# Convolution taps that read PSUM directly, three projection banks, and one bank for transposes, in an SSD scan stage

## The chip, the cores and the metric

The kernel runs on one core of a Trainium2 chip. Five engines work side by side, each through its own list of instructions in order, and meet through semaphores: TensorE (PE; its weight loads are PEld), VectorE (DVE), ScalarE (ACT), GpSimd (POOL) and SyncE (SP), which issues the DMA loads. TensorE writes its results into eight PSUM banks of 512 float32 columns. The metric is the device time of one execution in microseconds; lower is better.

## What is computed

A model of two layers over 256 latent tokens and 256 context tokens of width 1024, in float32. The first layer mixes by Fourier groups and attention and has a dense SwiGLU; the second has a bidirectional Mamba-2 SSD mixer and a mixture of eight experts, two per token. The change lies in the SSD mixer alone. Cut to what matters:

```python
proj = h @ w_in                                  # z, x, B, C, dt
xbc = silu(dwconv(xBC, conv_w, conv_b))          # 5 taps over the tokens, centred, zero ahead and behind
a_cum = cumsum(dt * A)                           # within chunks of 128 tokens, per direction
states = einsum('bcqgn,bcqgh,bcqghp->bcghpn', B, decay_end, xdt)
cb = einsum('bcign,bcjgn->bcijg', C, B)          # masked to a triangle
y = einsum('bcijg,bcijgh,bcjghp->bcighp', cb, decay, xdt) + C . prev . exp(a_cum)
gy = rms_norm((y_f + flip(y_b) + d_skip * x) * silu(z))     # per group of 512 channels
out = gy @ w_out
```

## The kernel before

The scan stage runs from about 655 to 930 us of the profiled execution. The 2048 channels are in four groups `g`; a group is ten slots `k`. In a slot every engine does a piece of `scan(g, k)` and beside it a piece of `project(g + 1, k)`, so the next group is projected while this one is scanned; `project(0, k)` has ten slots of its own ahead of that. Each engine's order is written out by hand in the functions printed below; waits are counts on semaphores.

In `project`, TensorE multiplies a chunk of 128 channels by all tokens (L1368 to L1370: each product as three partial ones of high and low parts; 24 matmuls of 512 columns for an x chunk). Slots 0 to 3 bring four x chunks, 4 and 5 the B and C chunks, 6 to 9 the z chunks of the group being scanned (from the second scan on). Chunks alternate between banks 0 and 1. ScalarE then runs `conv_in`: the middle tap with its bias into `cacc` (L2258), and a copy of the chunk with two zero columns at either end into `cpad` (L2260), which frees the bank (`pr_copy`). VectorE's `conv` adds the four side taps from `cpad` (L3057; each adds one shifted, scaled copy to `cacc`; the last increments `cv_acc`). ScalarE's `conv_out` applies SiLU (L2271, `cv_out`), TensorE's `to_tok(g, i)` transposes the chunk to token rows (L1389, banks 4 and 5 in turn, slots 5 to 9), and ScalarE's `tok` copies it out (L2276, `tr_copy`). `cb` is the C-B product (L1413, bank 4, slot 9), masked on VectorE (L3085, `cb_m`).

In `scan(g, k)`, unit `q` is a pair of heads in one direction. `bc(g, q)` spreads the cumulated decays over the partitions (L1425, banks 2 and 3). VectorE's `seg` subtracts them (L3100), ScalarE's `ce_` and `m_` take exponentials (L2342, L2350), GpSimd multiplies by C (L959), VectorE's `mul` by the masked C-B product (L3108), and `yy(g, q)` multiplies by x and by the state (L1465). `yy(g, k - 2)` is the last thing in TensorE's slot `k`; `seg(g, q)` waits for `yy(g, q - 2)`. `state_ctx` and `state_lat` (L1432, slots 1 and 3) make the states in bank 4; GpSimd prepares their input (L945). The high halves of the weights are cast on GpSimd (L926), the low halves made on VectorE (L2678).

After a group's scan, VectorE's `gated` adds the skip and multiplies by the gate (L3129, L3134), ScalarE squares (L2377), TensorE sums over channels against ones in `late(g, 2)` (L1543, bank 5), and ScalarE's `late(g, 3)` copies the sums out (L2380, `gn_copy`). `norm_ab` and `norm_lo` (L3062 to L3069) finish the normalised group for the output projection. `fill` and `late_fill` (L1010) are matmuls on constants into a spare bank, put where TensorE has nothing else to do.

Of the kernel before, what the change touches and what calls it, by code (L numbers as in the profile page):

```python
# [227 lines left out]
def build(nc, A, out):  # L228
    es = ExitStack()
    with es:  # L230
# [137 lines left out]
        cpad = [s0.take(2 * 260).rearrange("p (s n) -> p s n", s=2) for _ in range(2)]  # L368
# [546 lines left out]
        def _(pool):  # L915
# [81 lines left out]
        def _(pe):  # L997
# [355 lines left out]
            def proj(kind, g, i, h):  # L1353
# [6 lines left out]
                for c in range(2):  # L1360
                    if h == 0 and n > 0:
                        pe.wait_ge(pr_copy, 2 * n - 1 + c)
                    w = 512 if kind == "x" or (kind == "bc" and c == 0) else SEQ
                    o = bank[c][:, 0:w]
# [10 lines left out]
            def to_tok(g, i):  # L1375

                pe.wait_ge(cv_out, 6 * g + i + 1)
                if g * 5 + i > 1:
                    pe.wait_ge(tr_copy, g * 5 + max(i - 1, 0))
                if i == 1 and g > 0:  # L1380
                    pe.wait_ge(st_done, g * NEV)
                if i == 0 and g > 1:
                    pe.wait_ge(gn_copy, g - 1)
                if i == 0 and g == 0:
                    pe.wait_ge(zs_done, 1)
                for b in range(NBLK):
                    src = bT[:, b * P:(b + 1) * P] if i == CONV_B else \
                        xs[:, g % 2 if b in LAT else 2, i, (b % 2) * P:(b % 2 + 1) * P]
                    m = pe.transpose(bank[5 - i % 2][:, b * P:(b + 1) * P], src, ident)  # L1389
# [17 lines left out]
            def cb(g):  # L1407
                pe.wait_ge(cv_out, 6 * g + 6)
                pe.wait_ge(tr_copy, 5 * g + 4)
                if g > 0:  # L1410
                    pe.wait_ge(st_done, g * NEV)
                for b in range(2):
                    m = mm(bank[4][:, b * P:(b + 1) * P], bT[:, b * P:(b + 1) * P],  # L1413
# [4 lines left out]
            def bc(g, q):  # L1418
# [70 lines left out]
            def project(g, k):  # L1489
# [14 lines left out]
                if k == 9 and g == 0:  # L1504
                    fill(bank[2][:, 0:256], 3)
                if k >= 5:
                    to_tok(g, k - 5)
                if k == 9:
                    if g == 0:
                        fill(bank[2][:, 0:256], 3)  # L1510
                    cb(g)

            def late_fill(g, n):

                pe.wait_ge(*((pr_copy, 12) if g == 0 else (gn_copy, N_GROUPS - 1)))
                fill(bank[0][:, 0:256] if g == 0 else bank[5][:, 256:512], n)
# [33 lines left out]
            fill(bank[2][:, 0:256], 4)  # L1550
# [57 lines left out]
            fill(bank[2][:, 0:256], 4)  # L1608
# [339 lines left out]
        def _(act):  # L1948
# [294 lines left out]
            def conv_in(g, i):  # L2243
# [29 lines left out]
            def tok(g, i):  # L2273
                act.wait_ge(tr_t, 5 * g + i + 1)
                dst = btok[g % 2][:, :, :] if i == CONV_B else xtok[g % 2][:, :, i * P:(i + 1) * P]
                A_(dst, v3(bank[5 - i % 2][:, :], NBLK), ACT.Copy).then_inc(tr_copy, 1)  # L2276

            def zs(g, i):
                u = ssd_at[("z", g, i)]
                for c in range(2):  # L2280
# [4 lines left out]
                    A_(gy[:, 4 * g + 2 * i + c, :], bank[c][:, 0:SEQ], ACT.Copy).then_inc(pr_copy, 1)  # L2285
# [87 lines left out]
            def late(g, k):  # L2373
# [299 lines left out]
        def _(dve):  # L2673
# [366 lines left out]
            def conv(g, i):  # L3040
# [5 lines left out]
                o = v3(cacc[n % 2][:, 0:ns * SEQ], ns)  # L3046

                def tap(t):
                    a = V_CONVW + t * 24 + ch
                    return cpad[n % 2][:, 0:ns, t:t + SEQ], cols[:, a:a + 1]  # L3050
# [449 lines left out]
```

## Time and profile before

| | |
|---|---|
| median of 3 runs | 1866.86 us (1866.38 to 1867.4) |
| the profiled execution | 1866.04 us, span 1864.1 us, 1.94 us around it |
| mean granted TensorE clock | 0.993 |
| busy share of the span | PE 97%, DVE 61%, ACT 48%, POOL 7% |
| DMA | 498.21 MB, mean 267 GB/s |
| `bc` of groups 0, 1, 2, 3 starts at | 698.76, 765.49, 832.47, 899.39 us |

The busy shares are means over very different stages: attention and the dense layer, the scan, and a long stretch of expert weights at the end. What the scan stage is worth must be read in its own windows, which the last row gives as bounds of the four scans (66.73, 66.98 and 66.92 us for the first three). Most of TensorE's projection rows are single matmuls that follow each other every 0.23 us (512 columns) or 0.12 us (256 columns).

### The profile page before, as it was taken

The numbers are of one execution on the slowest core, as the hardware profiler recorded it, in microseconds if no ns is written. First come the engines' busy times: TensorE is split into PE (matmuls) and PEld (weight loads), VectorE is DVE, ScalarE is ACT, GpSimd is POOL, SyncE is SP. The second block draws the span as 40 slices with busy tenths as digits, with TensorE's granted clock in tenths as the row PEclk, the third lists the DMA queues.
The fourth block names the chain that finished last, engine by engine and source line by source line (L and its number), as shares of the span: only waits on it lengthen the run. The fifth ranks groups of instructions, "written<-read, shape, count | busy, mean of one in ns | idle before, by whom it ended". The sixth has DMA issues, their size and how long they took to land.

```text
span 1864.1 us, 25616 instructions
## 1 busy us (share of the span) xinstructions
PE 1799.0 (97%) x10135; PEld 1319.2 (71%) x10136; DVE 1144.9 (61%) x1453; ACT 893.3 (48%) x1410; POOL 138.3 (7%) x107
## 2 busy tenths in 40 slices
PE   6989999999999999899999999999999999999997
PEld 5976788888888877677788566665666666655563
DVE  3266476765657787698867665555555565545544
ACT  3335573222246645465666455455454454444433
POOL 1000000000000124444510000000000000000000
PEclk9999999999999999999999999999999999999999
DMA  9456215656355532022249999999999999999995
GB/s 355 145 204 250 91 46 181 209 197 202 137 196 188 164 93 68 26 89 68 91 163 375 368 390 405 409 412 413 412 405 412 412 413 410 408 412 412 412 407 240
DMA packets 182457, 498.21 MB, mean 267 GB/s; under 512 B 10347, under 2 KB 62907, under 8 KB 167995
## 3 DMA queue, kind: packets, MB, share of 16 engines
q1 hardware_dynamic: 181760, 495.93, 70.5%
q8 instruction: 83, 1.36, 0.3%
q10 hardware_dynamic: 571, 0.57, 0.1%
q14 instruction: 43, 0.35, 0.1%
HBM read 495.42 MB, written 1.05 MB: 266 GB/s over the span
## 4 chain that ended last, share of the span: by engine, by line
PE 75%; DVE 9%; DMA 5%; SPq 4%; ACT 3%; issue 2%; POOL 1%; ACTq 0%; DVEq 0%; POOLq 0%
PE bank L1003 12%; PE bank L1004 11%; PE bank L1005 11%; PE bank L1693 9%; PE bank L1685 4%; PE bank L1268 4%; PE bank L1270 4%; PE bank L1269 4%; DMA raw<-in_moe_gu_w_dram 3%; DVE ar L3057 3%; SPq L853 2%; SPq L848 1%; DVE lo L2678 1%; PE bank L1368 1%; PE bank L1369 1%
## 5 line engine op out<-in xcount | busy, mean ns | idle before, releaser
L2697 DVE TENSOR_TENSOR lo<-raw,hi 128x1024 fp32r<-128x1024 f32 x182 | 216.3, 1221 | 171.4 <-ACT hi L1987 169.8
L2678 DVE TENSOR_TENSOR lo<-raw,hi 128x1024 fp32r<-128x1024 f32 x172 | 213.5, 1247 | 145.8 <-ACT hi L1967 142.4
L1967 ACT ACTIVATE hi<-raw 128x1024 fp32r<-128x1024 f32 x130 | 137.2, 1061 | 260.1 <-PE bank L1270 172.7
L1987 ACT ACTIVATE hi<-raw 128x1024 fp32r<-128x1024 f32 x182 | 186.4, 1056 | 149.2 <-DMA raw<-in_moe_gu_w_dram 56.2
L1003 PE MATMUL bank<-hi,xg_t 128*128 128x512 f32 x448 | 182.5, 407 | 2.8 <-DVE lo L2697 1.2
L1004 PE MATMUL bank<-lo,xg_t 128*128 128x512 f32 x448 | 175.2, 391 | 0.0
L1005 PE MATMUL bank<-hi,xg_t 128*128 128x512 f32 x448 | 174.9, 390 | 0.0
L2697 DVE TENSOR_TENSOR lo<-ar,hi 128x1024 fp32r<-128x1024 f32 x94 | 112.0, 1222 | 93.1 <-ACT hi L1987 92.0
L1003 PE MATMUL bank<-hi,hth 128*128 128x512 f32 x400 | 160.0, 400 | 2.6 <-DVE lo L2697 2.6
L1004 PE MATMUL bank<-lo,hth 128*128 128x512 f32 x400 | 156.0, 390 | 0.0
L1005 PE MATMUL bank<-hi,htl 128*128 128x512 f32 x400 | 155.8, 390 | 0.0
L1268 PE MATMUL bank<-xh_t,hi 128*128 128x512 f32 (+1 forms) x384 | 142.9, 372 | 0.7 <-DVE xl_t L2752 0.7
L1269 PE MATMUL bank<-xl_t,hi 128*128 128x512 f32 (+1 forms) x384 | 142.6, 371 | 0.0
L1270 PE MATMUL bank<-xh_t,lo 128*128 128x512 f32 (+1 forms) x384 | 142.6, 371 | 0.0
L1987 ACT ACTIVATE hi<-ar 128x1024 fp32r<-128x1024 f32 x94 | 96.4, 1059 | 79.7 <-PE bank L1005 39.6
L1003 PEld LDWEIGHTS bank<-hi,xg_t 128*128 128x128 f32 x448 | 84.3, 188 | 56.2 <-DVE lo L2697 20.4
L1693 PE MATMUL bank<-raw,ar 128*64 128x512 f32 (+1 forms) x600 | 117.5, 535 | 0.0
L1368 PE MATMUL bank<-xh_t,hi 128*128 128x512 f32 (+1 forms) x288 | 102.7, 357 | 5.8 <-ACT ar L2260 4.0
L2697 DVE TENSOR_TENSOR lo<-out_slot,hi 128x1024 fp32r<-128x1024 f32 x60 | 71.8, 1222 | 52.7 <-ACT hi L1987 51.7
L926 POOL CAST hi<-raw 128x1024 fp32r<-128x1024 f32 x38 | 51.1, 1352 | 644.5 <-PE bank L1324 596.4
L1003 PEld LDWEIGHTS bank<-hi,hth 128*128 128x128 f32 x400 | 75.1, 188 | 33.4 <-DVE lo L2697 11.5
L1370 PE MATMUL bank<-xh_t,lo 128*128 128x512 f32 (+1 forms) x288 | 98.7, 343 | 0.0
(400 smaller groups left out, 3436.0 us busy)
## 6 DMA issues: line engine op xcount, KB each, us to landing
raw<-in_moe_gu_w_dram SPq DMA_DIRECT2D x126, 1024.0 KB, 16.7
raw<-in_moe_down_w_dram SPq DMA_DIRECT2D x60, 1024.0 KB, 16.9
ar<-in_moe_gu_w_dram SPq DMA_DIRECT2D x59, 1024.0 KB, 18.4
out_slot<-in_moe_gu_w_dram SPq DMA_DIRECT2D x39, 1024.0 KB, 16.4
ar<-in_moe_down_w_dram SPq DMA_DIRECT2D x33, 1024.0 KB, 16.1
raw<-in_ada_w_dram SPq DMA_DIRECT2D x14, 2048.0 KB, 8.8
raw<-in_ffn_gu_w_dram SPq DMA_DIRECT2D x22, 1024.0 KB, 5.2
raw<-in_ffn_down_w_dram SPq DMA_DIRECT2D x22, 1024.0 KB, 4.9
```

Of the source, the lines that this page charges most:

```text
L1003: mm(o, a_hi, w_hi, start=first, stop=False, **kw)
L1004: mm(o, a_hi, w_lo, start=False, stop=False, **kw)
L1005: return mm(o, a_lo, w_hi, start=False, stop=last, **kw)
L1268: mm(o, w_hi, xh[:, k, n0:n1], start=(k == 0), stop=False)
L1269: mm(o, w_hi, xl[:, k, n0:n1], start=False, stop=False)
L1270: m = mm(o, w_lo, xh[:, k, n0:n1], start=False, stop=(k == KC - 1))
L1368: mm(o, w_hi, xh[:, k, 0:w], start=(k == 0), stop=False)
L1693: m = mm(bank[3][64 * half:64 * half + 64, 0:n], xL[p % 2][:, c, :], w[:, t, half * n:(half + 1) * n], start=(c == 0), stop=(c == KC - 1), ...
L1967: A_(hi[:, p % SPL, :], raw[:, slot(u), (p % 2) * PIECE:(p % 2 + 1) * PIECE], ACT.Copy).then_inc(hi_ready, 1)
L1987: A_(hi[:, q % SPL, :], m_raw(i)[:, (q % 2) * PIECE:(q % 2 + 1) * PIECE], ACT.Copy).then_inc(m_hi, 1)
L2678: TT(lo[:, p % SPL, :], raw[:, u, h * PIECE:(h + 1) * PIECE], hi[:, p % SPL, :].bitcast(F32), ALU.subtract).then_inc(done, 1)
L2697: TT(lo[:, q % SPL, :], src[:, (q % 2) * PIECE:(q % 2 + 1) * PIECE], hi[:, q % SPL, :].bitcast(F32), ALU.subtract).then_inc(m_lo, 1)
```

## The change

The functions keep their work; what differs is where chunks lie, which instruction waits for which, and the order on two engines.

- The side taps read the projection's bank itself. `cpad`, its copy on ScalarE and its clearing on GpSimd are gone. A tap now covers only the columns that exist (254 or 255 of 256).
- Projection chunks rotate over banks 0, 1 and 5. A chunk waits for the last tap of the chunk three before it (`cv_acc`), or for the copy of a z chunk.
- All transposes go through bank 4, each waiting for ScalarE's copy of the one before. The norm sums go there too: `late` follows `scan` in TensorE's slot, waits for the state's eviction, and `state_ctx(g, 1)` waits for the sums' copy.
- The C-B product is made in bank 2, so `bc(g, 0)` waits until it has been masked.
- On VectorE, convolutions 0, 2 and 4 stand at the head of slots 2, 4 and 6, and 1, 3 and 5 behind the low-half splits of slots 3, 5 and 7.
- `late_fill` in the first scan waits for the group's last tap; fills change banks; ScalarE's SiLU of the first gate moves from slot 2 to slot 0.

```diff
+        PROJ_BANKS = (0, 1, 5)
+        def proj_bank(n, c):
+            return bank[PROJ_BANKS[(2 * n + c) % 3]]
...
                     if h == 0 and n > 0:
-                        pe.wait_ge(pr_copy, 2 * n - 1 + c)
+                        last = 2 * n + c - 3
+                        if last < 0:
+                            pe.wait_ge(zs_done, 1)
+                        else:
+                            before, g_, i_ = ssd_order[last // 2]
+                            if before == "z":
+                                pe.wait_ge(pr_copy, last + 1)
+                            else:
+                                pe.wait_ge(cv_acc, 6 * g_ + (2 * i_ if before == "x" else CONV_B) + last % 2 + 1)
...
             def to_tok(g, i):
-                if g * 5 + i > 1:
-                    pe.wait_ge(tr_copy, g * 5 + max(i - 1, 0))
+                if i > 0:
+                    pe.wait_ge(tr_copy, g * 5 + i)
...
             def cb(g):
-                pe.wait_ge(tr_copy, 5 * g + 4)
                 if g > 0:
-                    pe.wait_ge(st_done, g * NEV)
+                    pe.wait_ge(ce_exp, g * NQ - 1)
...
             def bc(g, q):
+                if q == 0:
+                    pe.wait_ge(cb_m, g + 1)
...
             def state_ctx(g, d):
-                pe.wait_ge(cb_m, g + 1)
+                if d == 1 and g > 0:
+                    pe.wait_ge(gn_copy, g)
...
             def late_fill(g, n):
-                pe.wait_ge(*((pr_copy, 12) if g == 0 else (gn_copy, N_GROUPS - 1)))
+                pe.wait_ge(*((cv_acc, 12) if g == 0 else (pr_copy, 2 * len(ssd_order) - 2)))
...
                 for k in range(SLOTS):
+                    scan(g, k)
                     if g > 0:
                         late(g - 1, k)
-                    scan(g, k)
...
             def conv_in(g, i):
-                A_(cpad[n % 2][:, 0:ns, 2:2 + SEQ], v3(src, ns), ACT.Copy).then_inc(pr_copy, 1)
...
             def conv(g, i):
-                    x, w = tap(t)
-                    STT(o, x, w, o, ALU.mult, ALU.add).then_inc(cv_v if t < D_CONV - 1 else cv_acc, 1)
+                    a, by = V_CONVW + t * 24 + ch, t - D_CONV // 2
+                    to = o[:, :, max(0, -by):SEQ - max(0, by)]
+                    STT(to, x[:, :, max(0, by):SEQ - max(0, -by)], cols[:, a:a + 1], to, ALU.mult, ALU.add
```

On VectorE, from slot 4's `seg(1, 4)` (the first row) to slot 6's `seg(1, 6)` in the second scan, before:

```order
L3100 TENSOR_TENSOR ar<-bank,ar 128x512 [waits yy_t,bc_t]
L2678 TENSOR_TENSOR lo<-raw,hi 128x1024 [waits g_hi]
L3057 SCALAR_TENSOR_TENSOR ar<-ar,cols 128x512 [waits pr_copy]
L3057 SCALAR_TENSOR_TENSOR ar<-ar,cols 128x512 [waits cv_v] x3
L3108 TENSOR_TENSOR ar<-ar,raw 128x512 [waits mt_exp]
L3100 TENSOR_TENSOR ar<-bank,ar 128x512 [waits yy_t,bc_t]
L2678 TENSOR_TENSOR lo<-raw,hi 128x1024 [waits g_hi]
L3057 SCALAR_TENSOR_TENSOR ar<-ar,cols 128x512 [waits pr_copy]
L3057 SCALAR_TENSOR_TENSOR ar<-ar,cols 128x512 [waits cv_v] x3
L3108 TENSOR_TENSOR ar<-ar,raw 128x512 [waits mt_exp]
L3100 TENSOR_TENSOR ar<-bank,ar 128x512 [waits yy_t,bc_t]
```

The same stretch after (the line numbers are those of the changed kernel: L3064 is a tap, L2689 the split, L3116 `mul`, L3108 `seg`):

```order
L3108 TENSOR_TENSOR ar<-bank,ar 128x512 [waits yy_t,bc_t]
L2689 TENSOR_TENSOR lo<-raw,hi 128x1024 [waits g_hi]
L3064 SCALAR_TENSOR_TENSOR ar<-bank,cols,ar 128x2x254 [waits pr_copy]
L3064 SCALAR_TENSOR_TENSOR ar<-bank,cols,ar 128x2x255 [waits cv_v] x2
L3064 SCALAR_TENSOR_TENSOR ar<-bank,cols,ar 128x2x254 [waits cv_v]
L3116 TENSOR_TENSOR ar<-ar,raw 128x512 [waits mt_exp]
L3108 TENSOR_TENSOR ar<-bank,ar 128x512 [waits yy_t,bc_t]
L3064 SCALAR_TENSOR_TENSOR ar<-bank,cols,ar 128x2x254 [waits pr_copy]
L3064 SCALAR_TENSOR_TENSOR ar<-bank,cols,ar 128x2x255 [waits cv_v] x2
L3064 SCALAR_TENSOR_TENSOR ar<-bank,cols,ar 128x2x254 [waits cv_v]
L2689 TENSOR_TENSOR lo<-raw,hi 128x1024 [waits g_hi]
L3116 TENSOR_TENSOR ar<-ar,raw 128x512 [waits mt_exp]
L3108 TENSOR_TENSOR ar<-bank,ar 128x512 [waits yy_t,bc_t]
```

Convolution 4 now follows `seg(1, 5)` directly, ahead of the split; convolution 3 keeps its place behind the split.

On TensorE, the end of slot 2 and the start of slot 3 of the last scan (`yy(3, 0)`, `bc(3, 3)`, `state_ctx(3, 1)`), before:

```order
L1465 MATMUL bank<-ar 64x128 [waits st_done,tr_copy,gy_v,ce_ready,mt_ready]
L1465 MATMUL bank<-ar 64x128 x7
L1425 MATMUL bank<-hth,htl 128x256 [waits ce_exp]
L1425 MATMUL bank<-hth,htl 128x256
L1432 MATMUL bank<-raw 128x512 [waits st_done,xe_ready,cb_m,tr_copy]
L1432 MATMUL bank<-ar,raw 128x512 [waits xe_ready]
```

After (L1477 is `yy`, L1555 the norm sums, L1435 `bc`, L1442 the state):

```order
L1477 MATMUL bank<-ar 64x128 [waits st_done,tr_copy,gy_v,ce_ready,mt_ready]
L1477 MATMUL bank<-ar 64x128 x7
L1555 MATMUL bank<-raw,con 128x256 [waits st_done,gq_done]
L1555 MATMUL bank<-raw,con 128x256 x3
L1435 MATMUL bank<-hth,htl 128x256 [waits ce_exp]
L1435 MATMUL bank<-hth,htl 128x256
L1442 MATMUL bank<-raw 128x512 [waits st_done,xe_ready,gn_copy,tr_copy]
L1442 MATMUL bank<-ar,raw 128x512 [waits xe_ready]
```

The norm sums of group 2, which stood ahead of `bc(3, 2)` a slot earlier, come behind `yy(3, 0)`, and `state_ctx(3, 1)` has `gn_copy` among its waits.

On TensorE, from the second half of slot 6's `yy` through slot 7 of the first scan, before (L1010 is a fill):

```order
L1465 MATMUL bank<-ar,raw 64x128 x2
L1465 MATMUL bank<-ar 64x128 x2
L1010 MATMUL bank<-con 128x256 [waits pr_copy]
L1010 MATMUL bank<-con 128x256 x2
L1425 MATMUL bank<-hth,htl 128x256 [waits ce_exp]
L1425 MATMUL bank<-hth,htl 128x256
L1389 MATMUL bank<-con,raw 128x128 [waits tr_copy,cv_out]
L1389 MATMUL bank<-con,raw 128x128 x3
L1010 MATMUL bank<-con 128x256 [waits pr_copy]
L1010 MATMUL bank<-con 128x256 x2
L1465 MATMUL bank<-ar 64x128 [waits tr_copy,st_done,ce_ready,mt_ready]
```

After:

```order
L1477 MATMUL bank<-ar,raw 64x128 x2
L1477 MATMUL bank<-ar 64x128 x2
L1013 MATMUL bank<-con 128x256 [waits cv_acc]
L1013 MATMUL bank<-con 128x256 x2
L1435 MATMUL bank<-hth,htl 128x256 [waits ce_exp]
L1435 MATMUL bank<-hth,htl 128x256
L1398 MATMUL bank<-con,raw 128x128 [waits tr_copy,cv_out]
L1398 MATMUL bank<-con,raw 128x128 x3
L1013 MATMUL bank<-con 128x256 [waits cv_acc]
L1013 MATMUL bank<-con 128x256 x2
L1477 MATMUL bank<-ar 64x128 [waits tr_copy,st_done,ce_ready,mt_ready]
```

The order of the rows is the same; both fills of slot 7 wait for `cv_acc`, the taps, in place of `pr_copy`.

## Rows read from the trace of the kernel before

**Rows 1.** Windows: length, busy PE, PEld, DVE, ACT, POOL (instructions), granted clock, DMA share, GB/s.

```profile
699.00:765.00 66.00, 58.60 (x342) 45.74 (x343) 48.24 (x55) 38.33 (x75) 29.23 (x22) 0.92 0.17 49
765.00:832.00 67.00, 63.91 (x432) 52.28 (x430) 54.05 (x59) 37.15 (x76) 31.01 (x22) 1.00 0.21 64
...
925.00:968.00 43.00, 43.00 (x270) 34.88 (x269) 34.41 (x41) 27.98 (x43) 6.62 (x5) 1.00 0.30 99
968.00:1864.00 896.00, 878.18 (x4079) 552.40 (x4077) 498.59 (x552) 434.37 (x540) 2.34 (x1) 1.00 0.99 395
```

**Rows 2.** SP's waits, and its timeline around 968 us.

```profile
SPq L833 <- DVE xl_t L3069: 7.5, 1, 7.5
...
968.48 8.94 SPq L853 DMA_DIRECT2D raw<-in_moe_gu_w_dram  x6
```

**Rows 3.** VectorE's groups, 655 to 930 us: busy us, mean ns, idle before.

```profile
L3057 DVE SCALAR_TENSOR_TENSOR ar<-ar,cols 128x512 f32<-128x512 f32 x80 | 84.3, 1054 | 2.1
L2678 DVE TENSOR_TENSOR lo<-raw,hi 128x1024 fp32r<-128x1024 f32 x37 | 49.4, 1337 | 2.8 <-POOL hi L926 2.8
L3100 DVE TENSOR_TENSOR ar<-bank,ar 128x512 f32<-128x512 f32 x29 | 19.5, 682 | 6.3 <-PE bank L1465 6.2
```

**Rows 4.** VectorE in time: start, length, instruction, idle time before it.

```profile
675.02 3.10 DVE L3057 SCALAR_TENSOR_TENSOR ar<-ar,cols 128x512 f32<-128x512 f32 x4
...
738.60 4.79 DVE L3057 SCALAR_TENSOR_TENSOR ar<-ar,cols 128x512 f32<-128x512 f32 x4
...
755.06 0.68 DVE L3100 TENSOR_TENSOR ar<-bank,ar 128x512 f32<-128x512 f32 x1
```

**Rows 5.** TensorE, then VectorE, ahead of the first scan.

```profile
698.76 0.50 PE L1425 MATMUL bank<-hth,htl 128*128 128x256 f32 x2 [0.56 <-DVE ar L3164]
...
694.63 0.42 DVE L3154 COPY ar<-bank 128x256 f32<-128x256 f32 x1
...
700.01 0.76 DVE L3085 TENSOR_TENSOR ar<-bank,con 128x256 f32<-128x256 f32 x2
```

**Rows 6.** The first scan's end: TensorE, ScalarE, and windows of it.

```profile
739.89 1.09 PE L1465 MATMUL bank<-ar 128*64 128x128 f32 x16
...
744.05 0.75 PE L1465 MATMUL bank<-ar 128*64 128x128 f32 x8 [2.19 <-DVE ar L3108]
...
745.59 2.69 PE L1010 MATMUL bank<-con 128*128 128x256 f32 x6
747.92 0.59 PE L1425 MATMUL bank<-hth,htl 128*128 128x256 f32 x2
...
759.52 1.12 PE L1389 MATMUL bank<-con,ar 128*128 128x128 f32 x4 [3.24 <-ACT ar L2271]
...
765.49 0.74 PE L1425 MATMUL bank<-hth,htl 128*128 128x256 f32 x4
...
759.68 0.58 ACT L2276 ACTIVATE ar<-bank 128x512 f32<-128x512 f32 x1
...
746.00:748.00 2.00, 2.00 (x7) 1.55 (x6) 1.89 (x4) 1.99 (x5) 0.52 (x1) 0.53 0.00 0
```

**Rows 7.** TensorE in the second scan; its waits (total us, times, longest).

```profile
808.42 1.09 PE L1465 MATMUL bank<-ar 128*64 128x128 f32 x16
...
PE bank L1368 <- ACT ar L2260: 2.0, 2, 1.4
...
PE bank L1368 <- ACT ar L2285: 0.9, 1, 0.9
```

**Rows 8.** TensorE, VectorE and ScalarE early in the last scan.

```profile
915.86 1.02 PE L1432 MATMUL bank<-raw 128*128 128x512 f32 x2
...
923.31 1.10 PE L1432 MATMUL bank<-raw 128*128 128x512 f32 x2 [1.69 <-POOL raw L945]
...
918.77 0.68 DVE L3100 TENSOR_TENSOR ar<-bank,ar 128x512 f32<-128x512 f32 x1
...
919.98 0.38 ACT L2380 ACTIVATE raw<-bank 128x256 f32<-128x256 f32 x1
```

More of the change, by code:

```diff
@@ L367, in build @@
         cbm = [a.take(512).rearrange("p (d b n) -> p d b n", d=2, b=2) for a in (s0, sx)]
-        cpad = [s0.take(2 * 260).rearrange("p (s n) -> p s n", s=2) for _ in range(2)]
+        s0.take(2 * 2 * 260)
         cacc = [s0.take(512) for _ in range(2)]
@@ L1388, in to_tok @@
                         xs[:, g % 2 if b in LAT else 2, i, (b % 2) * P:(b % 2 + 1) * P]
-                    m = pe.transpose(bank[5 - i % 2][:, b * P:(b + 1) * P], src, ident)
+                    m = pe.transpose(bank[4][:, b * P:(b + 1) * P], src, ident)
                 m.then_inc(tr_t, 1)
@@ L1446, in state_lat @@
                 if g == N_GROUPS - 1 and d == 0:
-                    fill(bank[5][:, 256:512], 3)
+                    pe.wait_ge(pr_copy, 2 * len(ssd_order) - 4)
+                    fill(bank[1][:, 256:512], 3)
                 pe.wait_ge(st_done, g * NEV + 2 * d + 1)
@@ L1504, in project @@
                 if k == 9 and g == 0:
-                    fill(bank[2][:, 0:256], 3)
+                    fill(bank[2][:, 256:512], 3)
                 if k >= 5:
@@ L1540, in late @@
                     pe.wait_ge(gq_done, g + 1)
-                    pe.wait_ge(tr_copy, min(5 * (g + 2), 5 * N_GROUPS))
+                    pe.wait_ge(st_done, (g + 1) * NEV + (2 if g < N_GROUPS - 1 else 0))
                     for c in range(4):
-                        m = mm(bank[5][:, 0:SEQ], ones, xs[:, g % 2, c, :], start=(c == 0), stop=(c == 3))
+                        m = mm(bank[4][:, 0:SEQ], ones, xs[:, g % 2, c, :], start=(c == 0), stop=(c == 3))
                     m.then_inc(gn_t, 1)
@@ L1549, in _ @@
                     decay_sums()
-            fill(bank[2][:, 0:256], 4)
+            pe.wait_ge(cv_acc, 4)
+            fill(bank[0][:, 0:256], 4)
             pe.wait_ge(dt_x, 3)
@@ L1607, in _ @@
             logits(1)
-            fill(bank[2][:, 0:256], 4)
+            fill(bank[2][:, 256:512], 4)
             pe.wait_ge(rt_v, 1)
@@ L3045, in conv @@
                 dve.wait_ge(pr_copy, 2 * conv_unit(g, i) + i % 2 + 1)
[L3046 to L3050, printed above, removed]
+                o, x = (v3(t[:, 0:ns * SEQ], ns) for t in (cacc[n % 2], proj_bank(conv_unit(g, i), i % 2)))
                 side = [t for t in range(D_CONV) if t != D_CONV // 2]
@@ L3073, in project @@
                 lo_to(used_by(g - 1, k) + SPL - 1)
+                if g < N_GROUPS and k in (3, 5, 7):
+                    conv(g, k - 2)
                 if g == N_GROUPS:
@@ L3138, in scan @@
                     gated(g - 1)
+                if g + 1 < N_GROUPS and k in (2, 4, 6):
+                    conv(g + 1, k - 2)
                 if k in (2, 4):
@@ L3150, in _ @@
             for k in range(SLOTS):
+                if k in (2, 4, 6):
+                    conv(0, k - 2)
                 project(0, k)
```

35 lines of the change are left out of this document (14 added, 21 removed).

## The prediction

> **What bounds the kernel now.** I read the stages first [rows 1]. From 968 us on, the DMA share is 0.99 at 395 GB/s: the expert weights are streamed without a gap, and their length does not depend on the scan. So I asked what starts the stream. SP's queue waits 7.5 us for VectorE's L3069, the last normalised group of the scan stage, and issues the first expert load at 968.48 [rows 2]. Whatever the scan stage gains or loses ahead of that moves the end one for one, as far as it reaches the last group.
>
> Then the stage itself [rows 1]. TensorE works 63.91 of 67 us in the second scan (the third is the same), 58.60 of 66 in the first, 43.00 of 43 from 925 to 968. So TensorE sets the pace, with about 3 us to win in each middle scan and about 7 in the first, where the granted clock also falls to a mean of 0.92. VectorE is the second: 48 and 54 us of these scans.
>
> **The taps.** A 512-column tap has a mean of 1054 ns over 80 [rows 3]. Four taps at 675.02 take 3.10 us, four at 738.60 take 4.79 [rows 4]. The work is the same; GpSimd is busy for 29 to 31 us of a scan [rows 1], and I take its spans for what draws out the second. L3100, which reads a bank and one tensor in SBUF at the same times, keeps a mean of 682 over 29 [rows 3]. I therefore take four taps that read a bank as 3.1 us, and four of the short ones (half the columns) as 1.9, a little over half. VectorE saves about 80 x (1.054 - 0.775) = 22 us, and something on the 16 short ones. Bounds: 682 ns each, or 1054, no gain.
>
> That is the row; the Trainium skill (VectorE: DVE Perf Modes, the TRN2 errata and the rules for kernel authors) speaks against the edit: 62 cycles more per instruction from PSUM, and a copy to SBUF first where many operations follow. By it 96 taps would cost an estimated 6.2 us more than their undisturbed length. The trace shows no such cost here: L3100, with a bank among its inputs, takes 682 ns for as many columns [rows 3], an undisturbed tap from SBUF 775 [rows 4].
>
> The 24 copies taken from ScalarE matter only where TensorE waited for them: twice in a middle scan, 2.0 us in all [rows 7].
>
> **Into the first scan.** `bc(0,0)` ran at 698.76; the masking product L3085 ran behind L3166 from 700.01 to 700.77 [rows 5]. Now `bc(0,0)` waits for that product: alone +2.0. But the chain of decay work ahead of it begins at 694.63, right behind the last eight taps [rows 5]. Those get shorter and earlier, by four to eight times the 0.28 us above; I let it start 1.5 us sooner; then `decay_sums`, put back by the transposes' single bank, is next. I take +0.5; bounds -0.5 and +2.0.
>
> **The first scan, slots 5 to 9.** `yy(0,3)` starts at 739.89, so `seg(0,5)` ends near 741.7. In the new order come conv 4 (3.1), the low-half split L2678 (1.2; its mean of 1337 ns [rows 3] holds drawn-out ones), `mul` and `seg` (0.6 each): 747.2. Then conv 5: 1.9, so 749.1. `late_fill` in slot 7 now waits for that last tap, and `bc(0,7)`, a transpose and `yy(0,5)` are queued behind it. TensorE would be there at about 743.9: the 2.19 us before `yy(0,4)` go, since `mul(0,4)` comes earlier, while the transpose ahead of it now waits about 1 us for ScalarE's copy. So it idles 5.2 us where it idled 2.19. After that idle the granted clock fell to 0.53 [rows 6], and the fill took 2.3 us to the next instruction [rows 6]. I expect the same: fill to 751.4, `bc` and transpose to 752.3, fill, `yy(0,5)` done at 754.9. `seg(0,7)` then starts at 755.1. It started at 755.06 [rows 4], held up by VectorE: the stall is paid out of slack that the cheaper taps make. From there the old chain runs on to the last transpose at 759.52 and to `bc(1,0)` at 765.49 [rows 6], except that this transpose now also waits for ScalarE's copy of the one before (759.68 + 0.58 [rows 6]): +0.8. Bounds: -3.3, if conv 5 is done as early as `yy(0,4)` allows (745.7) and the tail runs at full clock, and +5.2, if the idle is paid in full.
>
> **The two middle scans.** Three waits go: two for the copies, 2.0 together, and 0.9 for a z copy [rows 7]. New: the second z chunk of slot 6 takes the bank that conv 4 reads. Conv 4 stands behind `seg(1,5)` on VectorE, and that behind `yy(1,3)` (808.42 to 809.45 [rows 7]). So the taps run 810.3 to 813.4, and the chunk, due at 811.2, waits 2.2 us. Conv 5 is done before slot 8. In slot 3 `state_ctx` waits for the copy of the norm sums, which were just moved ahead of it: 0.4. Net -2.9 + 2.6 = -0.3 each, -0.6 together. Bounds: -2.9 each (no new wait) to +1.4 (taps no shorter, 3.9 in place of 2.2).
>
> **The last scan.** `state_ctx(3,1)` ran at 915.86 [rows 8]. It now waits for ScalarE's copy L2380 of group 2's sums. That stands on ScalarE behind L2342, the exponential of unit (3,2), and that waits for VectorE's `seg(3,2)` at 918.77. VectorE's work up to there holds no taps, so nothing makes it earlier: the copy ends at 920.4, and TensorE waits 4.6 us. The 1.69 us that it waited for GpSimd at 923.31 [rows 8] fall inside this, since it comes there that much later. Net +2.9, and TensorE has no gap from 925 on to take it up in [rows 1]. Bounds 0 and +4.6.
>
> **At nothing:** the moved fills and the C-B product's new bank (same instructions), and the gate's SiLU two slots earlier, beside TensorE's first projections. The memsets were in no one's way. No DMA is added or moved.
>
> **Sum:** 0.5 + 0.8 - 0.6 + 2.9 = +3.6. On the profiled 1866.04 that is 1869.6; the median of the runs lies 0.8 above that execution.
>
> **Rivals.** (a) *VectorE's relief reaches TensorE.* Conv 5 is early, the clock stays up, the z chunks don't wait: 0.5 - 3.3 - 5.8 + 2.9 = -5.7, 1860.3. For it: the first scan's idle of 7 us sits where VectorE is full. Against: conv 4 is queued behind `yy` in every scan, and the stall in the last scan has no taps in it. (b) *The fill in slot 7 is paid in full.* It decides if `seg(0,7)` starts later than 755.06: then each microsecond of TensorE's idle counts, up to 5.2 in place of 0.8: +8.0, 1874.0. For it: the clock at 746 to 748. Against: the slack worked out above. (c) *The taps get no shorter*, from GpSimd or from the bank's own cost: conv 5 ends at about 752, `bc(1,0)` 3.6 us later than before, +1.4 in each middle scan: 0.5 + 3.6 + 2.8 + 2.9 = +9.8, 1875.8. Against: L3100's rows. By the skill's rule named above it would go part of this way, 6.2 of the 22 us.
>
> **How the numbers follow.** About 0.2%, 3.7 us, is what a measurement of this kernel tells from no change. My forecast has 0.50; its own range, 1866 to 1872, is within that bound in 0.41 and slower in 0.09. (a) has 0.24, nearly all faster. (b) has 0.16 and (c) 0.10, both slower. That gives 0.23, 0.42 and 0.35. The range from 1861 to 1874 leaves out about half of (a) and most of (c).
>
> **What would show it.** L3064 (the taps) at a mean near 0.75 in place of 1.05 and no longer drawn out beside GpSimd. A wait of TensorE for VectorE's taps of about 5 us ahead of a fill in slot 7 of the first scan. One of about 2 us ahead of a z chunk in each middle scan. One of 4 to 5 us at `state_ctx(3,1)` for the copy of the sums. The first expert load near 972. I am wrong if the z chunks or that copy come in time, or if the first scan takes over 2 us more or less than 67.5 (66.73 before, [rows 6]).

## The result and the profile after

The changed kernel takes 1877.51 us (1875.87 to 1877.91, four runs) against 1867.05 (1866.38 to 1867.4, four runs): a ratio of 1.0064, 95% interval 1.0052 to 1.0076. It is 0.64% slower, 10 to 12 us, where +3.6 was forecast, and lies above the range (1861 to 1874). The execution profiled has a span of 1876.1 us, 12.0 more than before.

The stages first, cut where `bc(g,0)` starts (columns as in [rows 1]):

```profile
655.50:703.86 48.36, 43.41 (x233) 36.16 (x233) 38.47 (x62) 19.50 (x32) 8.87 (x9) 0.96 0.30 87
703.86:773.70 69.84, 59.45 (x349) 46.57 (x349) 40.10 (x52) 33.63 (x66) 24.28 (x20) 0.90 0.16 46
773.70:841.07 67.37, 65.08 (x430) 53.51 (x429) 47.94 (x60) 35.75 (x71) 28.47 (x23) 0.97 0.24 69
841.07:906.84 65.77, 63.47 (x431) 52.14 (x429) 48.89 (x61) 37.06 (x73) 29.78 (x25) 1.00 0.26 81
906.84:980.15 73.31, 69.22 (x442) 56.72 (x441) 58.40 (x70) 45.40 (x79) 18.60 (x14) 0.98 0.28 96
```

The last window ends with the first expert load, 980.15 in place of 968.48 [rows 2]: +11.67, and the rest of the program is as long as it was. With the starts of before (698.76, 765.49, 832.47 and 899.39) this splits as follows.

| stretch | before | after | difference | forecast |
|---|---|---|---|---|
| up to `bc(0,0)` | to 698.76 | to 703.86 | +5.10 | +0.5 |
| first scan | 66.73 | 69.84 | +3.11 | +0.8 |
| second scan | 66.98 | 67.37 | +0.39 | -0.3 |
| third scan | 66.92 | 65.77 | -1.15 | -0.3 |
| last scan to the first load | 69.09 | 73.31 | +4.22 | +2.9 |

TensorE's longer waits (start of the instruction behind the wait; in brackets the wait and what ended it; L1379 projection, L1398 transposes, L1013 fill, L1442 state, L1477 `yy`):

```profile
672.50 0.50 PE L1379 MATMUL bank<-xh_t,hi 128*128 128x512 f32 x1 [2.66 <-DVE ar L3064]
...
756.03 2.93 PE L1013 MATMUL bank<-con 128*128 128x256 f32 x6 [6.58 <-DVE ar L3064]
...
768.85 1.09 PE L1398 MATMUL bank<-con,ar 128*128 128x128 f32 x4 [2.57 <-ACT ar L2287]
...
822.12 0.39 PE L1379 MATMUL bank<-xh_t,hi 128*128 128x256 f32 x1 [2.01 <-DVE ar L3064]
...
889.47 0.39 PE L1379 MATMUL bank<-xh_t,hi 128*128 128x256 f32 x1 [2.01 <-DVE ar L3064]
...
921.18 1.09 PE L1477 MATMUL bank<-ar 128*64 128x128 f32 x16 [0.88 <-DVE ar L3129]
...
927.64 1.10 PE L1442 MATMUL bank<-raw 128*128 128x512 f32 x2 [3.21 <-issue]
```

Five of the seven are where the new waits are: a projection chunk that waits for VectorE's taps of the chunk whose bank it takes (672.50, 822.12, 889.47), the fill that waits for the last tap (756.03), and `state_ctx(3,1)` at 927.64. That one's "issue" hides its cause, which ScalarE's timeline shows:

```profile
926.66 0.60 ACT L2353 ACTIVATE ar<-bank 128x512 f32<-128x512 f32 x1 [7.63 <-DVE ar L3108]
927.16 0.38 ACT L2391 ACTIVATE raw<-bank 128x256 f32<-128x256 f32 x1
```

L2391 is the copy of the norm sums; it ends at 927.54, and L2353 ahead of it had waited 7.63 us for `seg(3,2)`, as in [rows 8].

Behind several of these waits TensorE then ran at half its clock (2-us windows, last three columns granted clock, DMA share, GB/s; the second row lies within the wait of 6.58 us):

```profile
674.00:676.00 2.00, 2.00 (x6) 1.60 (x5) 1.97 (x3) 0.00 (x0) 0.00 (x0) 0.50 0.07 14
750.00:752.00 2.00, 0.00 (x0) 0.00 (x0) 2.00 (x2) 1.21 (x4) 2.00 (x2) 0.88 0.00 0
758.00:760.00 2.00, 2.00 (x9) 1.82 (x8) 0.00 (x0) 0.00 (x0) 0.00 (x0) 0.50 0.00 0
824.00:826.00 2.00, 2.00 (x15) 1.67 (x16) 1.59 (x2) 0.60 (x1) 1.04 (x1) 0.50 0.00 0
891.00:893.00 2.00, 2.00 (x25) 1.66 (x24) 2.00 (x3) 0.60 (x1) 1.39 (x1) 1.00 0.00 0
929.00:931.00 2.00, 2.00 (x8) 1.48 (x7) 0.44 (x1) 0.92 (x2) 1.34 (x1) 0.50 0.87 288
```

0.50 is the 1.2 GHz level. The 2.01 us ahead of 822.12 and the 2.01 us ahead of 889.47 are the same wait in two scans; behind the first the clock is 0.50, behind the second 1.00. That is most of the 1.6 us by which the two scans differ.

VectorE's taps, and its order at the end of the first scan:

```profile
L3064 DVE SCALAR_TENSOR_TENSOR ar<-bank,cols,ar 128x510 f32<-128x510 f32 x40 | 29.9, 748 | 1.4
L3064 DVE SCALAR_TENSOR_TENSOR ar<-bank,cols,ar 128x508 f32<-128x508 f32 x40 | 29.8, 744 | 18.3 <-ACT ar L2270 17.6
...
746.86 3.09 DVE L3064 SCALAR_TENSOR_TENSOR ar<-bank,cols,ar 128x508 f32<-128x508 f32 x4
749.86 2.13 DVE L2689 TENSOR_TENSOR lo<-raw,hi 128x1024 fp32r<-128x1024 f32 x1
751.92 1.52 DVE L3116 TENSOR_TENSOR ar<-ar 128x512 f32<-128x512 f32 x1
...
753.96 2.02 DVE L3064 SCALAR_TENSOR_TENSOR ar<-bank,cols,ar 128x254 f32<-128x254 f32 x4
...
763.49 0.69 DVE L3108 TENSOR_TENSOR ar<-bank,ar 128x512 f32<-128x512 f32 x1 [6.91 <-PE bank L1477]
```

The taps did what the change says: 744 to 748 ns each in place of 1054 [rows 3], GpSimd beside them or not (four in a row take 3.09 or 3.10 us all through the stage).

### The profile page after: what moved, and what is told of

The parts are those of the page before. It is cut to its first block, busy times and chain, and to the rows that moved or that the text cites. A ratio compares the mean times of both kernels' runs of the same rounds, so it can differ in the third digit from the quotient of the medians.

```text
span 1876.1 us, 25590 instructions
## 1 busy us (share of the span) xinstructions
PE 1803.7 (96%) x10135; PEld 1323.1 (71%) x10136; DVE 1121.2 (60%) x1453; ACT 883.6 (47%) x1386; POOL 125.2 (7%) x105
## 4 chain that ended last, share of the span: by engine, by line
PE 80%; DVE 6%; DMA 5%; SPq 4%; ACT 3%; issue 2%; ACTq 0%; POOL 0%; DVEq 0%; POOLq 0%
PE bank L1006 12%; PE bank L1007 11%; PE bank L1008 11%; PE bank L1706 9%; PE bank L1698 4%; PE bank L1271 4%; PE bank L1272 4%; PE bank L1273 4%; DMA raw<-in_moe_gu_w_dram 3%; PE bank L1379 2%; PE bank L1381 2%; PE bank L1380 2%; SPq L859 2%; PE bank L1477 2%; SPq L854 1%
## 5 line engine op out<-in xcount | busy, mean ns | idle before, releaser
L2689 DVE TENSOR_TENSOR lo<-raw,hi 128x1024 fp32r<-128x1024 f32 x172 | 216.2, 1264 | 146.7 <-ACT hi L1980 142.5
L1272 PE MATMUL bank<-xl_t,hi 128*128 128x512 f32 (+1 forms) x384 | 142.6, 371 | 0.0
L1379 PE MATMUL bank<-xh_t,hi 128*128 128x512 f32 (+1 forms) x288 | 104.6, 363 | 6.7 <-DVE ar L3064 6.7
L1380 PE MATMUL bank<-xl_t,hi 128*128 128x512 f32 (+1 forms) x288 | 99.9, 347 | 0.0
L1006 PEld LDWEIGHTS bank<-hi,hth 128*128 128x128 f32 x400 | 75.1, 188 | 32.9 <-DVE lo L2708 10.9
```

Source lines behind the costliest of these rows:

```text
L1006: mm(o, a_hi, w_hi, start=first, stop=False, **kw)
L1272: mm(o, w_hi, xl[:, k, n0:n1], start=False, stop=False)
L1379: mm(o, w_hi, xh[:, k, 0:w], start=(k == 0), stop=False)
L2689: TT(lo[:, p % SPL, :], raw[:, u, h * PIECE:(h + 1) * PIECE], hi[:, p % SPL, :].bitcast(F32), ALU.subtract).then_inc(done, 1)
```

## The experiments

The theory after the result: the taps are a gain, and three new waits (for the bank that the fourth projection chunk takes, at the fill in slot 7, at `state_ctx(3,1)`), with the half clock behind them, cost more than the gain. The rival: a tap in PSUM costs in itself, since it holds a bank longer, and the waits only show where; remove one and the next takes its place.

**e1: convolution (0,0) ahead of the end of the decay chain.**

```diff
@@ VectorE, decay chain @@
+            conv(0, 0)
+            lo_to(2 * S_GRP + SPL + 1)
             own(STT(p_, p_, 1.0, st2, ALU.add, ALU.mult))
...
-                if k in (2, 4, 6):
+                if k in (4, 6):
                     conv(0, k - 2)
```

> The changed kernel with convolution (0,0) and the low-half split behind it put ahead of the last six operations of the decay chain on VectorE; nothing else differs. Theory (late banks): the wait of 2.66 us at the fourth projection chunk, and the 1.9 us of half clock behind it, are what makes the first scan start 5.1 us late; they go, bc(0,0) starts near 699.5 in place of 703.86, and the kernel takes 4 to 5 us less than the changed one, about 1873. Rival (a tap in PSUM costs elsewhere: VectorE and TensorE share the bank, and the wait only shows where the work piles up): the wait comes back at the next chunk, bc(0,0) stays within 1 us of 703.9, about 1877.

Measured: 1.0038 (1.0025 to 1.0051) of the kernel before, where the changed one has 1.0064.

```profile
655.25:699.42 44.17, 41.80 (x232) 35.02 (x233) 37.51 (x62) 19.59 (x32) 9.48 (x9) 1.00 0.32 96
...
751.60 2.93 PE L1013 MATMUL bank<-con 128*128 128x256 f32 x6 [6.58 <-DVE ar L3045]
...
699.42:766.38 66.96, 56.58 (x349) 44.12 (x349) 40.08 (x52) 33.62 (x66) 24.28 (x20) 0.95 0.16 48
```

From the last instruction ahead of the projection (655.25; before 655.23) to `bc(0,0)` it takes 44.17 us; before it took 43.53, in the changed kernel 48.34. So without this wait the stretch costs +0.6, where the prediction had +0.5 for the whole of it. The rival's 703.9 is out: the wait did not come back. The other two rows show something the edit did not aim at: the fill still waits 6.58 us, but this execution has the full clock again sooner behind it (0.95 on the mean of the scan in place of 0.90), and the first scan takes 66.96 us in place of 69.84.

**e2: the fills in bank 0 wait for that bank's own last tap.** Convolution 3 is the last to read bank 0; the wait was for convolution 5.

```diff
-                pe.wait_ge(*((cv_acc, 12) if g == 0 else (pr_copy, 2 * len(ssd_order) - 2)))
+                pe.wait_ge(*((cv_acc, 10) if g == 0 else (pr_copy, 2 * len(ssd_order) - 2)))
```

> The changed kernel with one constant changed: the fills at the end of the first scan, which write bank 0, wait for tap group 10 (the last that reads bank 0) in place of 12. Theory (late banks): TensorE's idle of 6.58 us ahead of the fill goes, the clock stays up until the tail, and the first scan takes about 66 to 67 us in place of 69.84: 3 to 4 us less than the changed kernel, about 1874. Rival (slack): the chain on VectorE and ScalarE sets the end of this scan anyway, so that the idle moves to yy(0,5) and to the last transpose: less than 1 us, about 1877.

Measured: 1.0017 (1.0007 to 1.0027).

```profile
701.92:764.84 62.92, 57.00 (x348) 44.16 (x349) 39.97 (x52) 33.51 (x66) 24.26 (x20) 0.97 0.18 51
```

The first scan takes 62.92 us: 6.9 less than in the changed kernel and 3.8 less than before, twice what the theory gave. Of the 6.58 us of idle some 2 come back further on (1.87 us ahead of a transpose is the longest), so about 4.5 us of the 6.9 are idle time, and the rest goes with the granted clock (0.97 in place of 0.90). Beside e1, which kept the wait at a better clock, the gain is 4.0. That the shorter taps have a part in the gain over the kernel before fits e6 below, which has this same edit and taps from SBUF: 66.84 us, at a clock of 0.92.

**e3: the copy of group 2's sums ahead of the exponential of unit (3,2) on ScalarE.**

```diff
@@ ScalarE, scan(g, k) @@
                 elif 2 <= k < NQ:
+                    if k == 2 and g == N_GROUPS - 1:
+                        sums_out(g - 1)
                     ce_(g, k)
```

> The changed kernel with ScalarE's copy of group 2's norm sums put ahead of the exponential of unit (3,2), behind which it stood. Theory: state_ctx(3,1) no longer waits 3.2 us, the clock doesn't fall behind it (1.5 to 2 us), and the wait of 1.7 us for GpSimd's input of the last state comes back: 3 to 4 us less than the changed kernel, about 1874. Rival (the stall is taken up before the expert loads, as later slots have room): under 1 us.

Measured: 1.0034 (1.0023 to 1.0046).

```profile
905.06:973.92 68.86, 67.69 (x442) 55.47 (x441) 58.68 (x70) 45.17 (x79) 18.62 (x14) 1.00 0.31 102
```

68.86 us, 4.45 less than in the changed kernel, 0.2 less than before. Of the 4.45, some 1.5 are the half clock behind the wait (after_again, below, has 71.77 without it).

**e4: the three together.**

> The three edits before this one together. Theory (three separate waits, and the clock behind each): the savings add, 10 to 13 us less than the changed kernel, 1865 to 1867, level with the kernel before or up to 2 us faster. Rival (one common cost of the taps, of which the waits are only the places): clearly less than the sum of the three, 1870 or more.

Measured: 0.9981 (0.9971 to 0.9991), so 0.19% faster than the kernel before, and 15.5 us less than the changed one (1861.96 against 1877.51), more than the 10 to 13 expected.

```profile
655.68:703.24 47.56, 45.86 (x233) 38.40 (x233) 37.59 (x62) 20.00 (x32) 9.48 (x9) 0.89 0.30 89
703.24:766.30 63.06, 57.12 (x350) 44.22 (x348) 39.99 (x52) 33.09 (x65) 24.28 (x20) 0.97 0.17 51
766.30:832.10 65.80, 63.50 (x431) 52.17 (x429) 47.81 (x60) 35.72 (x71) 28.47 (x23) 1.00 0.24 71
832.10:899.46 67.36, 65.07 (x430) 53.45 (x428) 48.92 (x61) 37.02 (x73) 29.75 (x25) 0.97 0.26 80
899.46:968.32 68.86, 67.69 (x442) 55.47 (x441) 58.63 (x70) 45.17 (x79) 18.62 (x14) 1.00 0.30 101
```

The last four stretches are those of e2 and e3. The first is 47.6 us and not 44.2 as in e1, with the same code: here the clock is 0.50 from 692 to 700, behind a transpose's wait of 0.80 us that e1 has too, and in e1 it is 1.00 there. The median of ten runs is 3.9 us under the profiled execution, which fits a fall that most runs are without. The savings add (4.2, 6.9 and 4.5 us in the three traces, the clock included); the rival is out.

**after_again: the changed kernel once more**, to see what an execution varies in.

> The changed kernel itself once more, beside the others. Theory: its waits stand where they stood (2.66, 6.58, 2.01, 2.01 and 3.2 us); whether the granted clock falls behind one of the two waits of 2.01 us may differ from the first execution, and moves that scan by about 1.6 us. Rival: the falls stand at the same waits in every execution.

Measured: 1.0058 (1.0042 to 1.0073).

```profile
657.37:704.11 46.74, 41.82 (x233) 35.02 (x233) 38.43 (x62) 19.47 (x32) 8.85 (x9) 1.00 0.31 91
704.11:774.12 70.01, 59.62 (x349) 46.73 (x349) 40.10 (x52) 33.63 (x66) 24.29 (x20) 0.90 0.16 46
774.12:841.48 67.36, 65.06 (x430) 53.45 (x428) 47.94 (x60) 35.73 (x71) 28.47 (x23) 0.97 0.23 69
841.48:907.26 65.78, 63.48 (x431) 52.14 (x429) 48.86 (x61) 37.06 (x73) 29.78 (x25) 1.00 0.26 81
907.26:979.03 71.77, 67.68 (x442) 55.46 (x441) 58.39 (x70) 45.28 (x79) 18.59 (x14) 1.00 0.29 97
```

The waits stand where they stood. This time the clock stays at 1.00 in the first and the last stretch, and these are 46.74 and 71.77 us in place of 48.34 and 73.31: the half clock was 1.6 and 1.5 us. Of the two equal waits of 2.01 us it is again the first behind which it falls (0.97 against 1.00, 1.6 us), in e2 and e4 the second (65.8 against 67.3 and 67.4). So at these two waits the two executions agree, as the rival has it; they differ in the first and the last stretch, and kernels differ among each other.

**e7: constant matmuls ahead of the fourth chunk, no wait removed.**

```diff
+                    if h == 0 and n == 1 and c == 1:
+                        fill(bank[2][:, 256:512], 6)
```

> The changed kernel with six more constant matmuls (about 2.6 us) on TensorE just ahead of the fourth projection chunk's wait; no wait is taken away. Theory (the clock's price is its own term): the chunk starts at the same place, 672.5, but the granted clock stays at 1.00 behind it, bc(0,0) starts 1.5 to 2 us earlier than 703.86, and the kernel takes that much less than the changed one. Rival (the half clock comes from something else than the idle): bc(0,0) is at 703.9 or later.

Measured: 1.0056 (1.0040 to 1.0071), no different from the changed kernel.

```profile
672.00:676.00 4.00, 3.94 (x18) 2.96 (x17) 3.96 (x5) 0.63 (x1) 0.28 (x1) 1.00 0.02 6
688.00:692.00 4.00, 3.20 (x30) 2.99 (x28) 3.12 (x5) 2.90 (x5) 1.04 (x1) 1.00 0.27 94
692.00:696.00 4.00, 3.96 (x37) 3.03 (x36) 3.82 (x8) 0.00 (x1) 0.00 (x0) 0.71 0.00 0
696.00:700.00 4.00, 3.26 (x10) 2.83 (x11) 0.43 (x1) 3.54 (x6) 0.00 (x0) 0.50 0.00 0
```

The clock holds at 672 to 676, where it was 0.50 from 674 on in the first execution without the fill, and falls at 692 instead; `bc(0,0)` is at 704.05, where the rival had it. The theory missed: over the stretch it costs the same. What the fill did to the clock is not shown, as after_again held 1.00 at both places without it.

**e6: the three edits, with taps from a padded copy in SBUF again.**

```diff
-                   bias=cols[:, V_CONVB + ch:V_CONVB + ch + 1]).then_inc(pr_copy, 1)
+                   bias=cols[:, V_CONVB + ch:V_CONVB + ch + 1])
+                A_(cpad[n % 2][:, 0:ns, 2:2 + SEQ], v3(src, ns), ACT.Copy).then_inc(pr_copy, 1)
...
-                    STT(to, x[:, :, max(0, by):SEQ - max(0, -by)], cols[:, a:a + 1], to, ALU.mult, ALU.add
+                    STT(o, cpad[n % 2][:, 0:ns, t:t + SEQ], cols[:, a:a + 1], o, ALU.mult, ALU.add
```

> The kernel with the three edits, with the taps reading a padded copy in SBUF again, which ScalarE makes as before; banks, order and all waits of TensorE as in the three edits. Theory (a tap with a PSUM operand isn't drawn out by GpSimd): taps go back to a mean near 1.05 us, convolution 4 ends 1.5 to 2 us later and the wait for its bank in the middle scans grows from 2.0 to about 4; in all 6 to 12 us more than the three edits. Rival (where the taps read doesn't matter, VectorE has room): within 1.5 us of the three edits.

Measured: 1.0080 (1.0064 to 1.0095); against the three edits (0.9981) some 18 us more, above the 6 to 12.

```profile
L3054 DVE SCALAR_TENSOR_TENSOR ar<-ar,cols 128x512 f32<-128x512 f32 x80 | 84.2, 1054 | 17.0 <-ACT ar L2276 14.9
...
804.85 0.38 PE L1382 MATMUL bank<-xh_t,hi 128*128 128x256 f32 x1 [1.55 <-DVE ar L3054]
...
818.60 0.58 PE L1382 MATMUL bank<-xh_t,hi 128*128 128x256 f32 x1 [2.48 <-DVE ar L3054]
...
829.27 0.35 PE L1382 MATMUL bank<-xh_t,hi 128*128 128x256 f32 x1 [1.32 <-DVE ar L3054]
```

The taps are back at 1054 ns, and the second scan has four waits for them, 5.7 us in all, in place of one of 2.0 (the longest at 804.85 and 818.60; 829.27 is the fourth); the middle scans take 71 us. The edit puts in more than longer taps: ScalarE's copy stands ahead of them, and the bank is still held until the last tap, so the 18 us belong to these together. That they cost time here is shown; what the taps' length alone costs is not.

**e8: the three edits, with the old order of the convolutions in the scans.**

```diff
@@ VectorE, scan(g, k) @@
-                if g + 1 < N_GROUPS and k in (2, 4, 6):
-                    conv(g + 1, k - 2)
```

(They go behind the state's update and the split, as before the change.)

> The kernel with the three edits, with VectorE's order of the convolutions in the four scans as before the change (behind the state's update and the low-half split). Theory: convolution 4 starts a split later (1.2 us), so the wait ahead of the second z chunk grows from 2.0 to about 3.2 in each middle scan, 2 to 4 us more than the three edits. Rival (the order has no effect, the gain is the taps' alone): within 1 us.

Measured: 1.0114 (1.0098 to 1.0129), 25 us more than the three edits. Both sides missed it by far.

```profile
787.22 0.59 PE L1379 MATMUL bank<-xh_t,hi 128*128 128x512 f32 x1 [2.41 <-DVE ar L3050]
...
810.08 0.38 PE L1379 MATMUL bank<-xh_t,hi 128*128 128x256 f32 x1 [2.27 <-DVE ar L3050]
...
825.41 0.58 PE L1379 MATMUL bank<-xh_t,hi 128*128 128x256 f32 x1 [3.13 <-DVE ar L3050]
```

Not the z chunk alone waits longer (3.13, where 3.2 was expected). In slot 2 a chunk waits for convolution 0 (2.41), which then stood behind a state update that waits for TensorE, and in slot 4 one for convolution 2 (2.27); the middle scans take 76.6 and 75.1 us. The new order is not an extra: it carries the new rule for the banks.

**e5, e9: both chunks of a z pair in the halves of one bank**, on top of the three edits.

```diff
+            if ssd_order[n][0] == "z":
+                i = ssd_order[n][2]
+                o = bank[PROJ_BANKS[(2 * (n - i) + i) % 3]]
+                return o[:, c * SEQ:(c + 1) * SEQ]
             return bank[PROJ_BANKS[(2 * n + c) % 3]]
```

> The kernel with the three edits, and the two chunks of a z pair in the two halves of one projection bank (the one that convolution 3 has left), so that the second no longer takes the bank that convolution 4 reads; ScalarE copies both once the pair is done. Theory (late banks): the wait of 2.01 us ahead of the second z chunk goes in both middle scans, with the half clock behind it where there was one: 64 us a scan in place of 65.8 and 67.4, 4 to 5 us less than the three edits alone, about 1857. Rival (the wait moves to the copies or to seg): less than 1.5 us.

> The kernel with the three edits, and the two chunks of a z pair in the two halves of the one projection bank that convolution 3 has left; the second chunk adds to the bank without clearing it. Theory (late banks): the wait of 2.01 us ahead of the second z chunk goes in both middle scans, with the half clock behind it where there was one: about 64 us a scan in place of 65.8 and 67.4, 3 to 5 us less than the three edits alone, about 1857 to 1859. Rival (the wait moves to the copies of z or to seg): less than 1.5 us.

In e5 each chunk's first matmul has its start flag, and the second chunk starts between the two halves of the first one's sum. With this flag, the only difference from e9, the result is another one, and with it the choice of experts: e5 moves 542 MB, e9 498, and e5's 2021.54 us say nothing of the change. e9 sets the flag for the first chunk alone: 0.9966 (0.9954 to 0.9978), about 3 us less than the three edits, though the two intervals just overlap. The middle scans have 65.17 and 65.19 us, not 64:

```profile
820.06 0.36 PE L1389 MATMUL bank<-xh_t,hi 128*128 128x256 f32 x1 [1.61 <-DVE ar L3057]
```

The 2.01 us in slot 6 are gone, and 1.61 stand in slot 8, where the second pair still waited for convolution 5. So the wait moved on, though not to where the rival had it: it was one that I had left in.

**e10: in the first projection, every other transpose through bank 0. e11: that wait in slot 8 for convolution 4 in place of 5.**

```diff
-                    m = pe.transpose(bank[4][:, b * P:(b + 1) * P], src, ident)
+                    m = pe.transpose(bank[0 if g == 0 and i % 2 else 4][:, b * P:(b + 1) * P], src, ident)
...
+                        elif kind == "z" and i == 1 and g < N_GROUPS - 1:
+                            if c == 0:
+                                pe.wait_ge(cv_acc, 6 * (g + 1) + 5)
```

> The kernel before this one, and in the projection ahead of the first scan the second and fourth transposes go through bank 0, which convolution 3 has left by then, in place of bank 4. Theory (late banks): the waits of 0.80 and 0.78 us for ScalarE's copies go, and the decay sums behind the first of them come earlier; 0.5 to 1.6 us less than e9, more where the clock then stays up. Rival (the first scan's start is set by the masking product behind the decay chain on VectorE and ScalarE): within 0.5 us of e9.

> The kernel e10 with one wait eased: the second z pair lies in the bank of convolution 4, but its first chunk still waited for convolution 5; now it waits for convolution 4. In e9 and e10 a wait of 1.6 us for VectorE's taps stood there, in slot 8 of both middle scans, where the changed kernel has none. Theory (a chunk that waits for the taps of its bank's last reader waits for nothing else): these 1.6 us go, about 63.6 us a scan in place of 65.2, 3 us less than e10, about 1854. Rival (the wait passes to the exponentials' chain, since seg and yy are as late): under 1 us.

Measured: e10 0.9956 (0.9942 to 0.9969), e11 0.9952 (0.9938 to 0.9965); the interval does not tell e10 from e9, nor e11 from e10. The traces do, e10's middle scans first, then e11's first three scans:

```profile
760.24:825.42 65.18, 63.27 (x431) 52.09 (x429) 47.71 (x60) 35.01 (x71) 28.44 (x23) 1.00 0.24 70
825.42:890.59 65.17, 63.26 (x430) 52.08 (x429) 48.73 (x61) 36.60 (x73) 29.72 (x25) 1.00 0.27 81
...
696.80:758.14 61.34, 57.02 (x349) 44.13 (x349) 40.01 (x52) 33.52 (x66) 24.28 (x20) 0.97 0.18 52
758.14:821.73 63.59, 63.30 (x430) 52.10 (x428) 47.73 (x60) 35.09 (x71) 28.54 (x23) 1.00 0.22 67
821.73:885.30 63.57, 63.28 (x431) 52.11 (x429) 48.79 (x61) 36.57 (x73) 30.55 (x25) 1.00 0.26 84
```

In e10 the two waits of 0.80 and 0.78 us are gone, and the stretch up to `bc(0,0)` takes 43.1 us where e1, with them and at full clock, had 44.17: 1.1 less, within what was expected. In e11 the middle scans take 63.59 and 63.57 us, as expected; the first takes 61.34 as in e10 (61.32). The traces of e10 and e11 differ by 3.2 us from the projection to the first load, as expected; their measured ratios differ by 0.0004 (0.7 us), which the intervals cannot tell from nothing. e11 is the lowest of all versions, 0.48% under the kernel before: 1854.90 us beside 1863.33 on the same chip.

## Why the prediction was wrong

**What bounds the kernel** was right: the first expert load moved by 11.67 us, the span by 12.0.

**The taps** were right: 744 to 748 ns against the 775 taken. By the trace, the Trainium skill's price for PSUM (VectorE: DVE Perf Modes, the TRN2 errata) does not show in this kernel; a tap that reads the bank is no longer than the undisturbed one of [rows 4]. The Trainium skill's advice to copy first where many operations follow (VectorE: DVE Perf Modes, Rules for kernel authors) is not settled by these runs. The kernel before copies first and frees the bank with the copy; it is faster than the changed kernel and slower than e11. e6 copies too, but holds the bank to the last tap, and is some 18 us slower than the three edits. What draws out an operation with two SBUF inputs fits what the Trainium skill says (SBUF — State Buffer, Who interferes with whom): of a VectorE operation with two SBUF inputs and a GpSimd one that reads SBUF, one waits for the other. The trace agrees as far as it goes: 744 to 748 ns with one input in SBUF, 1054 on the mean with two.

**Into the first scan** is the step that failed most: +0.5 against +5.10. The sum weighed only the end of that stretch, `decay_sums` and the masking product, and e1 shows the stretch about as it was forecast (+0.6) once that beginning is mended. It left out, at nothing and without a reason, what the new rule does at its beginning. The fourth chunk takes the bank of the first and waits for convolution 0; that stands on VectorE behind the whole decay chain, which ended at about 669. The wait is 2.66 us, and the half clock behind it 1.6 more (after_again); 0.3 lies ahead of the projection (655.5 in place of 655.23).

**The first scan**: the wait was found, its size was not. The sum had convolution 5 done 50.3 us after `bc(0,0)`; it was 52.0 (755.9). The split at 749.86 (2.13) and the `mul` at 751.92 (1.52) were taken at 1.2 and 0.6; both read two tensors in SBUF, and GpSimd is busy for all of 750 to 752 in the window above. The price of 0.8 rested on `seg(0,7)` at 755.06, 56.3 us after `bc(0,0)`. It started 59.6 after it (763.49). The sum had the fill alone at the half clock, but the clock was 0.50 from 752 to 760, so that `bc`, the transpose, the second fill and `yy(0,5)` took 5.0 us (758.40 to 763.38) in place of the 3.5 reckoned. So rival (b) came about at just the point that it named, with 3.1 of its 5.2 us, and by the prediction's own sign (2 us more than 67.5) this step is wrong. Most of it is the half clock: in e1 convolution 5 is as late, 52.0 us after `bc(0,0)`, and the wait the same 6.58, but the clock is up again sooner and does not fall once more in the tail, and the scan takes 66.96 us, 0.2 more than before.

**The middle scans**: the wait came out at 2.01 (forecast 2.2) and the one at `state_ctx` at about 0.3 (0.4). That their sum agrees, -0.76 against -0.6, is luck: the scan without the fall of the clock gained 1.15 and not 0.3, and the fall in the other, 1.6 us, was in no term. What brought the 0.85 beyond the forecast is not shown.

**The last scan**: the wait is 3.21 and a further 0.88 before it, in place of 4.6; with the clock up it is +2.7 (after_again: 71.77) for a forecast of +2.9, in the first execution +4.22.

**Rivals.** (a) did not come true for this kernel, but e2 shows its mechanism: 62.92 us once the fill does not wait. (c) is out.

The half clock behind a new wait is the term that was missing throughout: the sum had it in one place only, the fill. Its size can be estimated from the same stretches at a better clock: 46.74 and 71.77 (after_again), 66.96 (e1) and twice 65.77 make 317.0 us up to the first load, +3.8 on the 313.25 before, where the profiled execution has +11.4 from the same place. So some 7.6 us of it were the clock. The +3.8 is near the +3.6 forecast by luck alone, as the terms differ: +3.2 in place of +0.5 into the first scan, -2.4 in place of -0.6 in the middle ones. What decides whether the clock falls, and for how long, stays open.

## What to carry to other kernels

When a buffer is released by a later step than before, list for each of its users, from the very first, where the releasing step stands in its engine's order and what that is queued behind; a gain in the step itself doesn't help a releaser that starts late. A wait on a count is worth reading for what it protects: two here (the fill in bank 0, the second z pair of e9) were for a reader of another bank. And price a new wait of TensorE with the half clock that can follow it, from nothing to 3.4 us a stretch here.

## What the runs showed of the hardware

- The same wait in the same code is followed by the half clock in one execution and not in another, or for a longer time: 1.6 us in a stretch of 47 (48.34 against 46.74), 3.4 in e4 against e1 (47.56 against 44.17), 2.9 in the first scan (69.84 against 66.96 in e1, each behind a wait of 6.58).
- Two sums that run side by side in the halves of one bank cannot both begin with a start flag: e5 and e9 differ in that flag alone, and all that follows from the gates is another (2021.54 us against 1859.75, the scans alike). The Trainium skill says so of the flag (PSUM — Partial Sum Buffer, PSUM: the matmul accumulator): the second start clears the marks of the first sum, whose next matmul then overwrites it in place of adding. Here this was not measured by itself.
- A tap that reads PSUM has the same length beside GpSimd as without it (744 to 748 ns over 80), where one from SBUF has 1054 on the mean, and 775 where it was undisturbed [rows 4].
